# Column sums of the modulation: one fp32 matmul replaced by two fp32r matmuls of a rounded part and the rest

**Profile.** The page is one execution under the profiler, slowest core; times in us unless marked ns, Lnnn a source line. Parts: engine busy times, 40 slices in busy tenths (PEclk is TensorE's granted clock), DMA queues, the critical chain, the costliest instruction groups (busy, mean ns, idle before and its releaser), DMA issues. The chain is left out here.

```text
span 2703.6 us, 35794 instructions
## 1 busy us (share of the span) xinstructions
PE 2604.1 (96%) x13421; PEld 2207.8 (82%) x13421; DVE 1831.4 (68%) x2193; ACT 1302.8 (48%) x2014; POOL 512.5 (19%) x729
## 2 busy tenths in 40 slices
PE   8999999999999999999999999999997699999996
PEld 7799998788898787778888898778876588888885
DVE  4277778732458888875557332489745788888887
ACT  4255553511344333333445121288722377777775
POOL 5722220000022222221101310022223200000102
PEclk9999999999999999999999999999998799999998
DMA  8700101211323445657655431001235699999998
GB/s 304 261 25 25 35 11 32 55 47 49 124 101 106 149 148 179 198 172 292 200 194 175 103 69 58 6 20 36 75 141 193 225 383 394 394 395 395 395 394 276
DMA packets 249515, 461.90 MB, mean 171 GB/s; under 512 B 16588, under 2 KB 138176, under 8 KB 247936
## 3 DMA queue, kind: packets, MB, share of 16 engines
q1 hardware_dynamic: 218944, 352.73, 37.2%
q0 software_dynamic: 30288, 106.84, 12.0%
q10 hardware_dynamic: 112, 0.03, 0.0%
HBM read 384.79 MB, written 65.32 MB: 166 GB/s over the span
## 5 line engine op out<-in xcount | busy, mean ns | idle before, releaser
L508 PE MATMUL ps<-r,r 128*128 128x512 f32 (+4 forms) x10508 | 2305.1, 377 | 11.9 <-DVE r L672 3.8
L508 PEld LDWEIGHTS ps<-r,r 128*128 128x128 f32 (+1 forms) x10508 | 1881.6, 189 | 364.5 <-issue 11.5
L485 ACT ACTIVATE r<-f 128x2048 fp32r<-128x2048 f32 (+2 forms) x339 | 503.9, 1495 | 386.2 <-PE ps L508 383.0
L3734 DVE TENSOR_TENSOR r<-f,r 128x2048 fp32r<-128x2048 f32 x188 | 429.1, 2291 | 63.9 <-ACT r L485 62.5
L493 DVE TENSOR_TENSOR r<-f,r 128x1024 fp32r<-128x1024 f32 (+1 forms) x151 | 169.0, 1133 | 323.6 <-ACT r L485 323.6
L508 PE MATMUL ps<-f,f 128*128 128x128 f32 (+1 forms) x1218 | 154.4, 278 | 1.6 <-ACT f L1285 1.0
L508 PEld LDWEIGHTS ps<-f,f 128*128 128x128 f32 x1218 | 146.3, 195 | 3.8 <-issue 2.3
L876 DVE SCALAR_TENSOR_TENSOR f<-f,misc,f 128x1023 f32<-128x1023 f32 (+29 forms) x120 | 146.0, 1255 | 0.0
L2013 ACT ACTIVATE r<-f 128x512 fp32r<-128x512 f32 x140 | 87.1, 629 | 72.8 <-PE ps L508 57.4
L3752 POOL DMA_INDIRECT ff_scratch<-f,misc x15 | 29.0, 1936 | 474.1 <-ACT f L3863 442.5
L2020 DVE TENSOR_TENSOR r<-f,r 128x512 fp32r<-128x512 f32 x140 | 106.8, 766 | 7.4 <-ACT r L2013 7.3
(11 more groups left out here) (349 smaller groups left out, 2284.5 us busy)
## 6 DMA issues: line engine op xcount, KB each, us to landing
f<-in_w_gate_dram SPq DMA_DIRECT2D x64, 1024.0 KB, 8.5
f<-in_w_up_dram SPq DMA_DIRECT2D x64, 1024.0 KB, 10.4
f<-in_w_down_dram SPq DMA_DIRECT2D x64, 1024.0 KB, 8.2
f<-in_w_in_dram SPq DMA_DIRECT2D x56, 512.0 KB, 4.4
f<-in_w_ada_dram SPq DMA_DIRECT2D x96, 256.0 KB, 4.7
f<-in_w_ffn_in_dram SPq DMA_DIRECT2D x80, 256.0 KB, 4.1
hid_scratch<-f POOLq DMA_DIRECT2D x77, 256.0 KB, 2.8
f<-hid_scratch SPq DMA_DIRECT2D x35, 512.0 KB, 5.2
```

The costliest lines, as they stand in the source:

```text
L485: self.act.activation(hi, raw, ACT.Copy).then_inc(self.sem(st.name + "_hi"), 1)
L508: return self.pe.matmul(o, left, right, start=start, stop=stop, skip_group_check=True)
L3734: self.dve.tensor_tensor(es.lo[i % 4], es.raw[i % 8], es.hi[i % 4].bitcast(F32), ALU.subtract).then_inc(self.sem("e_lo"), 1)
```

**Old kernel.**

| what | value |
|---|---|
| median of 3 runs | 2703.32 us (2697.89 to 2703.9) |
| profiled execution, its own time | 2704.92 us |
| its span | 2703.6 us |
| TensorE busy | 2604.1 us (96%) |
| VectorE busy | 1831.4 us (68%) |
| ScalarE busy | 1302.8 us (48%) |
| GpSimd busy | 512.5 us (19%) |
| the modulation's sums (line 1868) | 841.9 to 1199.9 us of the span |

**Task.**

```python
mod = jnp.einsum('bd,dn->bn', jax.nn.silu(c), w_ada[layer]) + b_ada[layer]
mod_c = jnp.einsum('d,dn->n', jax.nn.silu(c_ctx), w_ada[layer]) + b_ada[layer]
sh1, sc1, g1, sh2, sc2, g2 = [m[:, None, :] for m in jnp.split(mod, 6, axis=-1)]
csh1, csc1, cg1, csh2, csc2, cg2 = jnp.split(mod_c, 6, axis=-1)
```

```python
gu = h2 @ w_ffn_in[l]                                    # 1024 x 1024 by 1024 x 5632
x = x + (jax.nn.silu(gu[..., :D_FF]) * gu[..., D_FF:]) @ w_ffn_out[l]
```

**Change tried.** The accumulator is split: ScalarE rounds it to fp32r (`asum_hi`), VectorE subtracts that (`asum_lo`, in place of the accumulator), and TensorE adds both over the partitions by two fp32r matmuls into one row. The high parts take the place of two of the four tiles of the load ring, which is left with two: the load of tile n now waits for the sums of tile n-2, not n-4. The matmul, the copy out and the store come one step later.

```diff
-        self.araw = [f(153 + 2 * j, 512) for j in range(4)]
+        self.araw = [f(153 + 2 * j, 512) for j in range(2)]
+        self.asum_hi = [self.r(157 + 2 * j, 512) for j in range(2)]
+        self.asum_lo = [[self.r(o, 512) for o in at] for at in ((165, 161), (167, 163))]
...
+        self.ones_col = nc.alloc_sbuf_tensor_at("ones_col", [P, 8], F32R, offset=base + 201 * 1024 + self.mpos * 4)[:, 0:1]
...
     def sp_ada(self, n):
-        if n >= 4:
-            sp.wait_ge(*sem("asum", self.sums_of(n - 3)))
+        if n >= 2:
+            sp.wait_ge(*sem("asum", self.sums_of(n - 1)))
...
-        sp.dma_start(self.araw[n % 4], wada[:, c, q * 512:(q + 1) * 512]).then_inc(sem(f"ad_in{n % 4}"), 16)
+        sp.dma_start(self.araw[n % 2], wada[:, c, q * 512:(q + 1) * 512]).then_inc(sem(f"ad_in{n % 2}"), 16)
...
+    def act_ada(self, q):
+        act, sem = self.act, self.sem
+        act.wait_ge(*sem("asum", self.sums_of(8 * q + 8)))
+        if q == 0:
+            act.activation(self.ones_col, self.ones[:, 0:1], ACT.Copy)
+        else:
+            act.wait_ge(*sem("ada_mm", q))
+        for r in range(1 + (q < 4)):
+            act.activation(self.asum_hi[r], self.asum[r][q % 2], ACT.Copy).then_inc(sem("asum_hi"), 1)
+
+    def dve_ada_low(self, q):
+        dve, sem = self.dve, self.sem
+        for r in range(1 + (q < 4)):
+            dve.wait_ge(*sem("asum_hi", self.rows_copied(q) + r + 1))
+            dve.tensor_tensor(self.asum_lo[r][q % 2], self.asum[r][q % 2], self.asum_hi[r].bitcast(F32),
+                              ALU.subtract).then_inc(sem("asum_lo"), 1)
+
     def pe_ada(self, q):
         pe, sem = self.pe, self.sem
-        pe.wait_ge(*sem("asum", self.sums_of(8 * q + 8)))
+        pe.wait_ge(*sem("asum_lo", self.rows_copied(q + 1)))
...
         for r in range(1 + (q < 4)):
-            t = self.mm(self.ps[0:1, 6 + r, :], self.ones[:, 0:1], self.asum[r][q % 2], True, True)
+            o = self.ps[0:1, 6 + r, :]
+            self.mm(o, self.ones_col, self.asum_hi[r], True, False)
+            t = self.mm(o, self.ones_col, self.asum_lo[r][q % 2], False, True)
...
-                if self.ada_step(q) + 2 == t:
+                if self.ada_step(q) + 3 == t:
                     self.pe_ada(q)
...
+            for q in range(12):
+                if self.ada_step(q) + 1 == t:
+                    self.act_ada(q)
...
-                if self.ada_step(q) + 4 == t:
+                if self.ada_step(q) + 1 == t:
+                    self.dve_ada_low(q)
+                if self.ada_step(q) + 5 == t:
                     self.dve_ada(q)
...
-                if self.ada_step(q) + 5 == t:
+                if self.ada_step(q) + 6 == t:
                     self.pool_ada(q)
...
-        loads += [(-2, 1, n) for n in range(4)] + [(self.sums_of(n - 3), 1, n) for n in range(4, 96)]
+        loads += [(-2, 1, n) for n in range(2)] + [(self.sums_of(n - 1), 1, n) for n in range(2, 96)]
```

More of the change, by code:

```diff
@@ L257, in memory @@
         self.turn_sign = m(1)
+        self.mpos = (self.mpos + 7) // 8 * 8
+        self.ones_col = nc.alloc_sbuf_tensor_at("ones_col", [P, 8], F32R, offset=base + 201 * 1024 + self.mpos * 4)[:, 0:1]
+        m(8)
         places = (dict(Q=(80, 84), K=(88, 93), L=(98, 153), C=(102, 157)),
@@ L1857, in dve_ada_sums @@
             if r == 0:
-                dve.wait_ge(*sem(f"ad_in{n % 4}", 16 * (n // 4 + 1)))
+                dve.wait_ge(*sem(f"ad_in{n % 2}", 16 * (n // 2 + 1)))
                 if n == 0:
@@ L1862, in dve_ada_sums @@
                     dve.wait_ge(*sem("ada_mm", q - 1))
-            acc, by, w = self.asum[r][q % 2], self.cf[:, c, r:r + 1], self.araw[n % 4]
+            acc, by, w = self.asum[r][q % 2], self.cf[:, c, r:r + 1], self.araw[n % 2]
             if c == 0:
```

**Predicted.** TensorE bounds the modulation sums before; after, VectorE sets the second half's pace. Nine pair loads cost 40 us, less 8 of lag, 32; less the first half's 4, +28, taken as +22: 2725 us, 2702 to 2745.

**Effect.** Slower: a run takes 1.4% more time than it did.

The kernel after takes 2738.94 us (median of 5 runs, 2733.63 to 2741.87), the kernel before beside it 2701.96 us (5 runs): a ratio of 1.0138, 95% interval 1.0127 to 1.0149. It is slower by 37 us. The profiled execution has a span of 2737.0 us, against 2703.6 us.

A forecast was written before the change was run, and what follows sets the result against it.

The forecast's parts named there:

- Stall for each pair load: Second half of the modulation sums: VectorE waits about 6.8 us for the modulation load behind every pair load.
- VectorE's cycle: Second half, seven products: VectorE takes 16.9 us of work plus 0.7 and 6.8, 24.4 us, against TensorE's 19.9 before.
- Shorter queues may land sooner: Loads of the smaller ring may land sooner, so the summed loss of 28 us was taken as 22.
- The first half absorbs its stalls: First half of the modulation sums, two sums a block: its stalls cost nothing and 4 us of gain stays.
- The lag that VectorE may have: VectorE may lag about 8 us, three products, until M4 waits for c22, before TensorE waits; 40 us become 32.
- The gain of the matmuls: On TensorE's path, sixteen fp32 matmuls of 0.98 us become two fp32r each, 0.47 us: 8.2 us back.

**Why the prediction was right in direction, and short by 14 us.**

The prediction said slower, 2725 us, 2702 to 2745, or 22 us more than before; 2738.94 was measured, 37 us more.

- **Main cause.** The split paid for its tiles with the load ring, cut from four tiles to two, and with that the loads of the modulation's weights came late: VectorE waited 73.3 us for them in place of 0.6, fell behind, and TensorE, the bound before, waited 35.9 us more than before (35.0 for the low part, 0.9 for the sum that product M4 needs). The ring of two alone, put into the kernel before, took 2736.66 us; the whole change with four tiles from tile 32 on took 2702.44 us, against 2703.53 us before.
- **Stall for each pair load: right, a little high.** The prediction put it at about 6.8 us, from where a load landed in the trace of before and where a ring of two would need it. Behind the nine pair loads of the second half the waits were 5.4 to 6.6 us, 6.0 on average (6.20 in the one at 1111.65 us). That one is made of two parts: the tile is free at 1102.26 us but the load is issued at 1106.57, behind the pair loads, and it lands after 5.1 us where the median is 2.9. With the pair loads put later in SyncE's order, the ring still of two, the kernel took 2705.87 us.
- **VectorE's cycle: right, in part by luck.** Forecast 24.4 us for seven products, 17.6 of work and 6.8 of stall; the pair loads of the second half follow each other by 24.3 us. In that stretch a cycle holds 17.3 us of work, 6.1 of waits for loads and 0.9 of other idle time, which the forecast did not have: two small errors cancel. For the cycle before the prediction gives 19.9 us, where the terms that it names come to 20.5; the trace has 20.1.
- **"Shorter queues may land sooner", 28 made into 22 us: wrong in its effect.** The median landing in the second half did fall, from 5.3 us to 2.9, but that median is of other loads. Those that VectorE waits for are the ones behind the pair loads: they land after 4.7 to 5.7 us, 5.1 on average, and before after 5.0 to 5.9, 5.6 on average. That half microsecond did not show in the cycle, which was as long as forecast. Without this step the forecast would have been 2731 us.
- **"The first half absorbs its stalls", and is 4 us faster: wrong.** TensorE waited 6.6 us there (1.12, 4.32, 0.90 and 0.25 us ahead of its four sums), and 1.2 us went to slower matmuls. From the feed-forward's first matmul to the fourth sum it took 229.7 us in place of 221.5; 2.7 of that is one product more ahead of the sum's later place, and the fourth sum's own gain of 1.1 is still to come, so the first half was some 4 us slower. With the pair loads later in the order one wait of 1.15 us was left.
- **Where the missing time lies.** The stretch of the sums is 39.0 us longer in the profiled executions, forecast 22. Of these 17 us, 6 are the step on shorter queues, some 8 the first half, and the rest, some 3, the second half.
- **Not in the sum: the granted clock.** After several of the waits it fell: 0.55 in the 6 us behind the wait of 9.92 us, 1.00 in the next 6. The Trainium skill, "TensorE: Matmul & The Clock Gate", Part 1, has TensorE at half its rate after idling, 1.2 GHz in place of 2.4; the trace agrees, 0.55 beside 1.00. Runs of 96 matmuls took 22.90 to 24.38 us after such waits in place of 21.92; over five of them that is 8.4 us. How much of it made the kernel longer is not shown: in the second half VectorE set the pace and waited for TensorE's products only 4.7 us in eight cycles, so slower matmuls can have filled time in which TensorE would have waited. With the ring of two alone TensorE's waits for VectorE were only 21.2 us, and yet the stretch was 33.2 us longer; its runs of 96 matmuls behind waits took up to 24.04 us in place of 22.05.
- **The lag that VectorE may have: misplaced.** The prediction let TensorE run on until product M4 needs a sum of VectorE's, about 8 us. It stopped earlier, at the matmul that adds the low part. With that matmul three steps later it did stop at that sum, and the time was 2735.95 us: a small error.
- **The gain of the matmuls: about right.** Forecast 8.2 us. Where nothing waits, eight products with one split sum take 22.25 us in place of 22.94, and sixteen with two 44.45 in place of 45.55: 8 x 0.69 and 4 x 1.10, 9.9 us. In the second half VectorE's pace swallows it, as forecast: TensorE only waits the longer.

The 39.0 us of the stretch are 35.9 us more idle time of TensorE and about 9.5 in its runs of matmuls at the low clock (8.4 in the second half, 1.2 in the first), less the 9.9 that the shorter matmuls give; the remaining 3.5 us are not traced to single instructions. Behind the stretch the two executions differ by 6.8 us the other way (1474.1 and 1467.3 us); with the ring of two alone, four tiles from tile 32 on, the pair loads later and the matmul later that part took 1472.5 to 1473.9 us, and why it was shorter in that one execution is not settled.

**What to carry to other kernels.**

When a change takes its memory from a load ring, follow the worst load, not the median one: find in the trace what the issuing queue puts ahead of it, and ask whether it still lands in the steps that the smaller ring leaves. An engine at 80% is the bound once it waits a quarter of its cycle, and its waits come back to the tuned engine as idle time and as a lower clock. Before giving up such a change, look at the order of the issues: with the ring still of two, moving the 1 MB loads one and a half steps back brought 2738.94 us to 2705.87. That only undoes the loss: the kernel before took 2703.53 us, and no form of the change that was run is clearly faster.

**What the hardware showed that was not expected.**

The granted clock also fell after some short waits, and not by their length alone: behind one of 2.19 us it was 0.72 in the next 6 us and the next 96 matmuls took 23.57 us; behind one of 2.00 us it was 1.00 and they took 21.92, and behind one of 2.63 us it was 1.00 in the next 11 us. Beside 36 us of added idle time, TensorE's runs of matmuls lost 9.5 us at the low clock.

The pair loads delay what is behind them by more than their issue: four DMAs hold SyncE 2.3 us, and the next load then takes 5.1 us in place of 2.9. The Trainium skill, "DMA: Bandwidth & Descriptors", section "Two DMAs through the same engine are not ordered", says that within one queue of one DMA engine descriptors start in order; these landings agree with that: the four pair loads, the last issued at 1106.2 us, land after 3.6 to 4.8 us, so by 1111.0, and the load behind them at 1111.6.
